# Where the low parts of the weights are made: two units on GpSimd, all others on VectorE

## Chip, cores and metric

The kernel runs on all 8 NeuronCores of one Trainium2 chip (two dies, cores 0 to 3 and 4 to 7). The metric is the device time in microseconds of the slowest core, as the median of several executions; lower is better. A core has TensorE (PE in the views), VectorE (DVE), ScalarE (ACT), GpSimd (POOL) and the queues that start transfers (SPq, ACTq, POOLq).

## What is computed

Two transformer-like blocks run one after the other on 512 tokens of width 1024. The first has 8 retention heads and 8 heads of sparse attention (compressed, selected and window branch); the second has a short convolution, block attention with 8 heads, cross attention to a memory of 256 rows, and a gated feed-forward of width 2816. Cut to the matrix products that matter here:

```python
h = rmsnorm(x, g_pre) * (1.0 + scale) + shift        # first_block
proj = h @ w_in                                      # 1024 x 3864, eight panels
...
blocks = t[:, cidx] + pe                             # compress
kc = jax.nn.silu(flat @ w1) @ w2
...
y = rmsnorm(mixed @ w_out, g_post); x = x + gate * y
...
k_m, v_m = jnp.split(mem_n @ w_mem_kv, 2, axis=-1)   # second_block
proj = h2 @ w_in_2
x = x + merged @ w_o
x = x + (jax.nn.silu(a) * b) @ w_down
```

All inputs and the result are float32.

## The kernel before

**Split operands.** A float32 product is done in TensorE's faster reduced type, with each operand split in two: a high part (the value rounded into type fp32r) and a low part (the value minus its high part). Every product is three matmuls, high times high, high times low, low times high (line 1153, `pj<-w_hi,a_hi`, `pj<-w_lo,a_hi`, `pj<-w_hi,a_lo`).

**Units.** The weights come as units of 512 rows by up to 512 columns, in a fixed order (`pl.units`). A unit is loaded by SyncE's queue into a raw buffer (`raw`), ScalarE makes its high part in two halves of 128x1024 (`high`, line 1446), then an engine makes its low part in two halves (`low`, line 855: one subtraction of two SBUF operands). Units 0 to 27 are those all cores compute for all 512 tokens: N1 (0, 1), N2 (2, 3), NQ (4, 5), RQ (6, 7), RK (8, 9), RV (10, 11), NG (12, 13), RG (14, 15), WO (16 to 19), MK (20, 21), MV (22, 23), K (24, 25), V (26, 27). From unit `OU` = 28 on each core computes only its own 64 tokens (and 4 before them). For units 0 to 27 raw, high and low buffers are double (`u % 2`).

**Beats and steps.** TensorE's program is a list of beats: one beat is one unit times one tile of 128 tokens, 12 matmuls. The first unit of a panel starts the sum, the second ends it, and after its beat j the result tile j is evacuated by VectorE or ScalarE. Between and in the middle of beats stand steps, which carry attention and transposes through four engines. For step k, TensorE does `scores(k)`, then `values(k-3)`, then `turn(k-2)` (transposes into bank `pt`); VectorE does `rows(k)` (row maxima, line 1980), `outputs(k-3)`, `take(k-2)`; ScalarE does `probs(k)` (exponentials, line 1499), then `take(k-2)` (a copy out of `pt`, line 1585). Each engine executes its list strictly in order, waiting on semaphores.

**Where the lows stand.** ScalarE makes the high part of unit u during the first beat of unit u-1: half 0 ahead of the steps in the middle of that beat, half 1 behind them; it has to wait for the end of unit u-2. On VectorE, the place for low parts is in the loop over beats, behind the evacuation and ahead of the steps at the beat's end. Before the change this place is used only for u >= 28. GpSimd has a list of its own: the low parts of units 0 to 27, the low parts of the normalised input (line 1047), of the sparse attention's keys (line 1094, 128x2048) and queries (line 1063), `gain_output` (line 1072, the product of the output projection with its gain), and the indirect DMA (line 1090) that gathers the core's own rows of the first block's result from DRAM. These stand in program order among the low parts.

**Who waits for a low part.** TensorE at the start of the unit and before its third row group; SyncE's queue, which may load unit u+2 only when both halves of unit u's low part are made.

The step kinds named below: `hid` is the hidden layer of the compression, 128 float32 matmuls of 64 columns (line 1210); it waits for VectorE's `cmv` (line 2010, eight additions) and for the weights `w1`, loaded by ScalarE's queue. Lines 1852, 1853, 1885 and 1892 to 1894 belong to VectorE's evacuation of N1, N2, NQ, RQ and RK; line 1797 is a product with reduction for the adaptive gains, 128x1024; lines 2096, 2097 and 2099 copy transposes out of `pt`.

Of the kernel before, what the change touches and what calls it, by code (L numbers as in the profile page):

```python
# [39 lines left out]
NT = S // P  # L40
# [557 lines left out]
def build(nc, t_in, x1_rows, out):  # L598
# [3 lines left out]
    NU = len(units)  # L602
    with ExitStack() as ctx:
# [6 lines left out]
        def sem(name):  # L610
            return ctx.enter_context(nc.semaphore(name))
# [178 lines left out]
        lo_dve_ready = sem("lo_dve_ready")  # L790
# [11 lines left out]
        lo_ready = sem("lo_ready")  # L802
# [31 lines left out]
        OU = pl.first_own_unit  # L834

        def query_halves(j):

            q = slice(P * j, P * j + P)
            even, odd = slice(0, DH), slice(DH, 2 * DH)
            for own, other, e in ((even, odd, 0), (odd, even, 1)):  # L840
                yield nqT[own, :, q], q_pair[own, e:H:2, q], q_pair[other, e:H:2, q]

        def wait_lo(eng, u, half):

            if u < OU:
                eng.wait_ge(lo_ready, 2 * u + half + 1)
            else:
                eng.wait_ge(lo_dve_ready, 2 * (u - OU) + half + 1)

        def low(V, eng, u, half):  # L850

            eng.wait_ge(hi_ready, 2 * u + half + 1)
            z = slice(2 * half, 2 * half + 2)
            hi, lo = hi_ring[pl.w_slot[u]], lo_ring[pl.w_slot[u]]
            return V.tensor_tensor(lo[:, z].rearrange("p k n -> p (k n)"), raw_ring[pl.raw_slot[u]][:, half],  # L855
                                   hi[:, z].rearrange("p k n -> p (k n)").bitcast(F32), ALU.subtract)
# [97 lines left out]
        with nc.Block() as block:  # L954
# [79 lines left out]
            @block.gpsimd  # L1034
            def _(pool):

                def lows(u):

                    for half in range(2):
                        low(nc.gpsimd, pool, u, half).then_inc(lo_ready, 1)  # L1040

                def h_low(n):

                    half, j = divmod(n, NT)
                    pool.wait_ge(stage_high, n + 1)
                    kt, q = slice(4 * half, 4 * half + 4), slice(P * j, P * j + P)
                    nc.gpsimd.tensor_tensor(a_lo[:, kt, q], stage[:, n % 4], a_hi[:, kt, q].bitcast(F32),  # L1047
                                            ALU.subtract).then_inc(h_taken, 1)

                lows(0)  # L1050
                for n in range(NT):
                    h_low(n)
                low(nc.gpsimd, pool, 1, 0).then_inc(lo_ready, 1)
                h_low(NT)
                low(nc.gpsimd, pool, 1, 1).then_inc(lo_ready, 1)
                for n in range(NT + 1, 2 * NT):
                    h_low(n)

                def query_lows(j):

                    pool.wait_ge(queries_high, j + 1)
                    for i, (value, part, _) in enumerate(query_halves(j)):
                        nc.gpsimd.tensor_tensor(part, value, part.bitcast(F32), ALU.subtract).then_inc(queries_split, 1)

                        pool.wait_ge(queries_split, 2 * j + i + 1)

                def gain_output(c, j):

                    wait_taken(pool, max(s["k"] for s in steps if s["kind"] == "gp"))
                    wait_evac(pool, [b["b"] for b in beats if b["name"] == "WO" and b["last"] and b["c"] == c][j])  # L1070
                    y, z = yo[:, j, 512 * c:512 * c + 512], slice(512 * c, 512 * c + 512)
                    nc.gpsimd.tensor_tensor(y, y, gp[:, z], ALU.mult).then_inc(y_gained, 1)

                for u in range(2, OU):
                    if u - 1 in units_of("WO")[1::2]:

                        c = units_of("WO").index(u - 1) // 2
                        low(nc.gpsimd, pool, u, 0).then_inc(lo_ready, 1)
                        gain_output(c, 0)
                        low(nc.gpsimd, pool, u, 1).then_inc(lo_ready, 1)  # L1080
                        for j in range(1, NT):
                            gain_output(c, j)
                    else:
                        lows(u)
                    if u == units_of("K")[0]:

                        pool.wait_ge(own_in, 32)
                        pool.wait_ge(x1_saved, 16 * NT)
                        pool.wait_ge(turned, count["turn"][max(s["k"] for s in steps if s.get("src") == "mem")])
                        nc.gpsimd.indirect_dma_start(x1o[0:R], None, x1_rows, bass.IndirectOffsetOnAxis(  # L1090
                            ap=own_token, axis=0)).then_inc(own_rows_in, 16)
                    if u == units_of("NQ")[1] + 1:
                        pool.wait_ge(keys_high, 1)
                        nc.gpsimd.tensor_tensor(k_lo, ncT, k_hi.bitcast(F32), ALU.subtract).then_inc(keys_split, 1)
                        pool.wait_ge(keys_split, 1)
                        for j in range(NT - 1):
                            query_lows(j)
                    elif u == units_of("NQ")[1] + 2:
                        pool.wait_ge(lo_ready, 2 * u + 2)
                        query_lows(NT - 1)  # L1100

            @block.tensor
# [645 lines left out]
            def _(dve):  # L1748
# [501 lines left out]
                for b in beats:  # L2250
                    for k in b["mid"]:
                        step(k)
                    evacuate(b)
                    for u in (pl.split_at.get(b["u"], []) if b["unit_first"] else []):
                        if OU <= u < NU:
                            for half in range(2):
                                low(V, dve, u, half).then_inc(lo_dve_ready, 1)
                    for k in b["steps"]:
                        step(k)
                    if b["name"] == "N2" and b["first"] and b["j"] < 3:  # L2260
                        gate_chunk(8 + b["j"])
                    if b["name"] == "NQ" and b["first"] and b["j"] == 0:
                        gate_chunk(11)
                    if b["name"] == "WY" and b["last"] and b["c"] == 1:

                        done(V.tensor_tensor(fold, ident[:, 0:OWN], ident[:, OWN:P], ALU.add), fold_ready, "fold")
                    if b["name"] == "K" and b["first"] and b["j"] == 0:
                        dve.wait_ge(own_in, 32)
                        V.tensor_copy(own_row, own_cst[0:R, O_ROW:O_ROW + 1])
                        done(V.tensor_copy(own_mask[0:R], own_cst[0:R, O_MASK:O_MASK + S]), mask_ready, "mask")  # L2270
# [48 lines left out]
```

## Time and profile before

| | |
|---|---|
| median of 3 executions | 844.64 us (843.5 to 847.99) |
| profiled execution, its own time | 842.17 us |
| span of the profiled slowest core (core 3) | 840.2 us |
| spans of the 8 cores | 828.2 to 840.2 us |
| mean granted TensorE clock, core 3 | 0.898 |
| VectorE low parts, GpSimd low parts of weights | 60, 56 |

A share of busy time is a mean over stages with different limits; the rows below are read stage by stage. In a row of the timeline, the bracket at its end is the idle time of that engine just before the row and what ended it.

### The profile page before, as it was taken

The numbers are of one execution on the slowest core, as the hardware profiler recorded it, in microseconds if no ns is written. First come the engines' busy times: TensorE is split into PE (matmuls) and PEld (weight loads), VectorE is DVE, ScalarE is ACT, GpSimd is POOL, SyncE is SP. The second block draws the span as 40 slices with busy tenths as digits, with TensorE's granted clock in tenths as the row PEclk, the third lists the DMA queues.
The fourth block names the chain that finished last, engine by engine and source line by source line (L and its number), as shares of the span: only waits on it lengthen the run. The fifth ranks groups of instructions, "written<-read, shape, count | busy, mean of one in ns | idle before, by whom it ended". The sixth has DMA issues, their size and how long they took to land.

```text
span 840.2 us, 10061 instructions; the slowest of 8 cores (828.2 to 840.2 us)
## 1 busy us (share of the span) xinstructions
PE 725.9 (86%) x3525; PEld 549.1 (65%) x3525; DVE 524.2 (62%) x980; ACT 387.9 (46%) x623; POOL 178.7 (21%) x86
## 2 busy tenths in 40 slices
PE   0376889899899899999999998979988989889785
PEld 0265769677777677778877886768644455466554
DVE  2697970567544555554543228514598669799996
ACT  2552110162234235353203467624658576597672
POOL 0256230372021022022202459642000000000000
PEclk9979775688789899999977999989999999899998
DMA  8994840110110110111001554362886769999960
GB/s 204 334 308 150 261 141 0 51 45 7 51 51 2 51 51 1 51 51 51 15 37 46 158 198 168 140 215 105 307 270 214 225 235 307 344 322 316 335 239 14
DMA packets 27234, 127.42 MB, mean 152 GB/s; under 512 B 3472, under 2 KB 8080, under 8 KB 16176
## 3 DMA queue, kind: packets, MB, share of 16 engines
q1 hardware_dynamic: 19808, 113.46, 40.3%
q10 hardware_dynamic: 7088, 13.03, 5.3%
q8 instruction: 29, 0.48, 0.2%
q0 software_dynamic: 288, 0.28, 0.1%
q14 instruction: 21, 0.17, 0.1%
HBM read 123.36 MB, written 2.36 MB: 150 GB/s over the span
## 4 chain that ended last, share of the span: by engine, by line
PE 54%; DVE 26%; DMA 6%; issue 6%; ACT 4%; POOL 2%; SPq 1%; DVEq 0%; ACTq 0%; POOLq 0%
PE pj L1153 30%; PE po L1400 5%; DVE a_lo L855 5%; DVE w_lo L855 5%; PE sc L1210 3%; DMA arena<-in_ada_t 3%; DVE arena L1797 3%; PE sc L1241 2%; PE pt L1357 2%; DMA arena<-in_b_gate 2%; PE po L1384 1%; PE sc L1240 1%; PE pt L1305 1%; DVE arena L1853 1%; DVE arena L1963 1%
## 5 line engine op out<-in xcount | busy, mean ns | idle before, releaser
L1153 PE MATMUL pj<-w_hi,a_hi 128*128 128x512 f32 (+2 forms) x492 | 213.3, 433 | 21.6 <-POOL a_lo L1047 11.9
L855 POOL TENSOR_TENSOR w_lo<-raw,w_hi 128x1024 fp32r<-128x1024 f32 x56 | 140.3, 2520 | 374.5 <-ACT w_hi L1446 374.4
L1153 PE MATMUL pj<-w_lo,a_hi 128*128 128x512 f32 (+2 forms) x492 | 201.5, 409 | 0.0
L1153 PE MATMUL pj<-w_hi,a_lo 128*128 128x512 f32 (+2 forms) x492 | 201.4, 409 | 0.0
L1153 PEld LDWEIGHTS pj<-w_hi,a_hi 128*128 128x128 f32 (+1 forms) x492 | 97.2, 198 | 43.5 <-issue 13.6
L1446 ACT ACTIVATE w_hi<-raw 128x1024 fp32r<-128x1024 f32 x82 | 83.9, 1053 | 64.3 <-PE pj L1153 56.4
L1153 PEld LDWEIGHTS pj<-w_hi,a_lo 128*128 128x128 f32 (+1 forms) x492 | 96.9, 197 | 25.4 <-issue 1.0
L1153 PEld LDWEIGHTS pj<-w_lo,a_hi 128*128 128x128 f32 (+1 forms) x492 | 97.5, 198 | 18.6 <-issue 0.6
L1499 ACT ACTIVATE arena<-sc,nmax 128x512 f32<-128x512 f32 (+5 forms) x76 | 40.7, 538 | 106.0 <-DVE nmax L1980 50.0
L1980 DVE TENSOR_REDUCE nmax<-sc 128x1 f32<-128x512 f32 (+5 forms) x76 | 36.2, 504 | 60.0 <-PE sc L1250 55.6
L855 DVE TENSOR_TENSOR a_lo<-arena,a_hi 128x1024 fp32r<-128x1024 f32 x56 | 65.9, 1220 | 0.6 <-ACT a_hi L1446 0.2
L1400 PE MATMUL po<-arena 128*128 128x64 f32 (+2 forms) x400 | 52.9, 278 | 11.5 <-ACT arena L1585 6.8
L1446 ACT ACTIVATE a_hi<-arena 128x1024 fp32r<-128x1024 f32 x56 | 56.5, 1050 | 7.2 <-PE pj L1153 3.4
L1400 PEld LDWEIGHTS po<-arena 128*128 128x128 f32 (+1 forms) x400 | 49.2, 193 | 15.7 <-issue 9.4
L1797 DVE CUSTOM_DVE_ANT_0 arena<-arena 128x1024 f32<-128x1024 f32 x24 | 41.1, 1749 | 16.8 <-DMA arena<-in_ada_t 16.5
L1153 PE MATMUL pj<-a_hi 128*68 128x512 f32 x100 | 41.9, 419 | 5.4 <-DVE a_lo L2149 5.4
L855 DVE TENSOR_TENSOR w_lo<-arena,w_hi 128x1024 fp32r<-128x1024 f32 x34 | 40.2, 1221 | 8.7 <-ACT w_hi L1446 8.4
L1153 PE MATMUL pj<-a_lo,a_hi 128*68 128x512 f32 x100 | 41.0, 410 | 0.0
L1446 ACT ACTIVATE w_hi<-arena 128x1024 fp32r<-128x1024 f32 x34 | 34.4, 1050 | 13.8 <-PE pj L1153 9.9
L1153 PE MATMUL pj<-a_hi,a_lo 128*68 128x512 f32 x100 | 40.7, 407 | 0.0
L1585 ACT ACTIVATE arena<-pt 128x512 f32<-128x512 f32 x40 | 23.9, 598 | 26.8 <-PE pt L1357 25.9
L855 DVE TENSOR_TENSOR w_lo<-raw,w_hi 128x1024 fp32r<-128x1024 f32 x26 | 30.7, 1222 | 8.9 <-ACT w_hi L1446 8.6
(273 smaller groups left out, 1091.0 us busy)
## 6 DMA issues: line engine op xcount, KB each, us to landing
raw<-in_weights SPq DMA_DIRECT2D x48, 1024.0 KB, 6.5
arena<-in_weights SPq DMA_DIRECT2D x45, 1024.0 KB, 9.7
arena<-in_ada_t SPq DMA_DIRECT2D x12, 1024.0 KB, 12.8
arena<-in_x SPq DMA_DIRECT2D x1, 2048.0 KB, 15.1
arena<-in_cmp_w_k ACTq DMA_DIRECT2D x1, 2048.0 KB, 11.6
arena<-in_cmp_w_v ACTq DMA_DIRECT2D x1, 2048.0 KB, 19.7
arena<-in_x ACTq DMA_DIRECT2D x1, 2048.0 KB, 13.3
x_rows<-arena ACTq DMA_DIRECT2D x4, 512.0 KB, 3.9
```

What stands on the lines that cost most here:

```text
L855: return V.tensor_tensor(lo[:, z].rearrange("p k n -> p (k n)"), raw_ring[pl.raw_slot[u]][:, half], hi[:, z].rearrange("p k n -> p (k n)") ...
L1153: mm = pe.matmul(dst, st[x], mv[y], start=b["first"] and i == 0 and z == 0, stop=b["last"] and i == last and z == 2)
L1210: mm = pe.matmul(dst[:, o:o + 64], w1[:, v, q, P * m:P * m + P], cmv[:, v, q].rearrange("p g n -> p (g n)"), start=q == 0, stop=q == 15)
L1240: pe.matmul(dst[:, o:o + w], q_pair[:, h, qs], k_hi[:, blk, 0:w], start=True, stop=False)
L1241: pe.matmul(dst[:, o:o + w], q_pair[other, h, qs], k_lo[other, blk, 0:w], start=False, stop=False)
L1357: mm = pe.transpose(pt[:, P * b:P * b + m], prob[0:m, k % 2, o + P * jb:o + P * jb + P], ident[0:m, 0:m])
L1400: mm = pe.matmul(po[0:m, w * i:w * i + w], probT[:, k % 2, P * b:P * b + m], v[:, jb], start=jb == 0, stop=jb == nb - 1)
L1446: A(hi_ring[pl.w_slot[u]][:, 2 * half:2 * half + 2].rearrange("p k n -> p (k n)"), raw_ring[pl.raw_slot[u]][:, half], ACT.Copy).then_inc(h ...
L1499: ins = A(prob[rows, k % 2, o:o + n], sc[k % 2][rows, o:o + n], ACT.Exp, bias=nmax[rows, k % 4, i:i + 1], accum_out=rsum[rows, k % 4, i:i ...
L1585: done(A(probT[:, k % 2], pt[:], ACT.Copy), taken_act, "t")
L1797: ins = V.tensor_tensor_reduce(out=ada_t[:, s, m], in0=ada_t[:, s, m], in1=crow, scale=1.0, scalar=0.0, op0=ALU.mult, op1=ALU.add, accum_o ...
L1980: ins = V.tensor_reduce(nmax[z, k % 4, i:i + 1], sc[k % 2][z, o:o + n], AX_X, ALU.max, negate=True)
```

## The change

`wait_lo` decides which semaphore says that a low part is ready. The bound between GpSimd's units and VectorE's moves from `OU` (28) to 2. GpSimd's program loses the low parts of units 2 to 27 (52 instructions), VectorE's gains them. The wait of GpSimd for its own low part ahead of the last query tile goes too.

```diff
         def wait_lo(eng, u, half):
 
-            if u < OU:
+            if u < 2:
                 eng.wait_ge(lo_ready, 2 * u + half + 1)
             else:
-                eng.wait_ge(lo_dve_ready, 2 * (u - OU) + half + 1)
+                eng.wait_ge(lo_dve_ready, 2 * (u - 2) + half + 1)
...
                         c = units_of("WO").index(u - 1) // 2
-                        low(nc.gpsimd, pool, u, 0).then_inc(lo_ready, 1)
-                        gain_output(c, 0)
-                        low(nc.gpsimd, pool, u, 1).then_inc(lo_ready, 1)
-                        for j in range(1, NT):
+                        for j in range(NT):
                             gain_output(c, j)
-                    else:
-                        lows(u)
...
                     elif u == units_of("NQ")[1] + 2:
-                        pool.wait_ge(lo_ready, 2 * u + 2)
                         query_lows(NT - 1)
...
                     for u in (pl.split_at.get(b["u"], []) if b["unit_first"] else []):
-                        if OU <= u < NU:
+                        if u < NU:
                             for half in range(2):
                                 low(V, dve, u, half).then_inc(lo_dve_ready, 1)
```

Lines behind the edit have numbers lower by 5 or 6 in the changed kernel. Three places show how the instructions move.

VectorE, first beat of unit 2, where `pt` is emptied between the last evacuation of N1 and the products of line 1797 (1791 now). Before:

```order
L1885 COPY arena<-arena 128x2x64
L1886 COPY arena<-pj 128x128
L2096 COPY arena<-pt 128x2x128
L2097 COPY arena<-pt 128x2x128
L1797 ISA arena,cols<-arena 128x1024
```

With the change:

```order
L1879 COPY arena<-arena 128x2x64
L1880 COPY arena<-pj 128x128
L2090 COPY arena<-pt 128x2x128
L2091 COPY arena<-pt 128x2x128
L855 TENSOR_TENSOR w_lo<-raw,w_hi 128x1024 x2
L1791 ISA arena,cols<-arena 128x1024
```

Two low halves (unit 3) now stand behind the copies out of `pt` and ahead of the products.

VectorE, in the attention steps, first beat of unit 11, whose result tile 0 of panel RV is evacuated by line 1905 (1899 now). Before:

```order
L1905 TENSOR_TENSOR arena<-pj,cst 128x512
L1980 TENSOR_REDUCE nmax<-sc 128x1
L2050 RECIPROCAL small<-rsum 128x2
L2054 SCALAR_TENSOR_TENSOR small<-glog,small 128x1
```

With the change:

```order
L1899 TENSOR_TENSOR arena<-pj,cst 128x512
L855 TENSOR_TENSOR w_lo<-raw,w_hi 128x1024 x2
L1974 TENSOR_REDUCE nmax<-sc 128x1
L2044 RECIPROCAL small<-rsum 128x2
L2048 SCALAR_TENSOR_TENSOR small<-glog,small 128x1
```

The low halves of unit 12 now stand between the evacuation and the row maxima that the exponentials wait for.

GpSimd, from the query tiles to the end of its program. Before:

```order
L855 TENSOR_TENSOR w_lo<-raw,w_hi 128x1024 x21
L1072 TENSOR_TENSOR arena<-arena,gp 128x512
L855 TENSOR_TENSOR w_lo<-raw,w_hi 128x1024
L1072 TENSOR_TENSOR arena<-arena,gp 128x512 x3
L855 TENSOR_TENSOR w_lo<-raw,w_hi 128x1024 x3
L1072 TENSOR_TENSOR arena<-arena,gp 128x512
L855 TENSOR_TENSOR w_lo<-raw,w_hi 128x1024
L1072 TENSOR_TENSOR arena<-arena,gp 128x512 x3
L855 TENSOR_TENSOR w_lo<-raw,w_hi 128x1024 x8
L1090 DMA arena<-x_rows,small 68x1024
L855 TENSOR_TENSOR w_lo<-raw,w_hi 128x1024 x6
```

With the change:

```order
L1063 TENSOR_TENSOR a_hi<-arena,a_hi 64x4x128 x8
L1072 TENSOR_TENSOR arena<-arena,gp 128x512 x8
L1085 DMA arena<-x_rows,small 68x1024
```

The gather (line 1090, now 1085) follows directly on the last gain; eight low halves that stood ahead of it are gone.

## Rows read from the trace of the kernel before

**Rows 1.** Page, part 1: busy time, share of the span and instructions of each engine.

```profile
PE 725.9 (86%) x3525; PEld 549.1 (65%) x3525; DVE 524.2 (62%) x980; ACT 387.9 (46%) x623; POOL 178.7 (21%) x86
```

**Rows 2.** Page, part 5: low parts; count, busy us, mean ns, idle before.

```profile
L855 POOL TENSOR_TENSOR w_lo<-raw,w_hi 128x1024 fp32r<-128x1024 f32 x56 | 140.3, 2520 | 374.5 <-ACT w_hi L1446 374.4
L855 DVE TENSOR_TENSOR w_lo<-raw,w_hi 128x1024 fp32r<-128x1024 f32 x26 | 30.7, 1222 | 8.9 <-ACT w_hi L1446 8.6
```

**Rows 3.** Timeline of TensorE, 60 to 165 us: two waits; start, duration, [idle before].

```profile
84.42 1.08 PE L1305 MATMUL pt<-cst,arena 128*128 128x128 f32 x4 [4.44 <-DVE arena L2097]
...
162.82 0.26 PE L1340 MATMUL pt<-cst,arena 64*128 64x64 f32 x1 [3.18 <-DVE arena L2167]
```

**Rows 4.** The chain that ended last: start, us, what.

```profile
123.64 27.54 PE sc L1210 x128
```

**Rows 5.** Groups of VectorE by form, 60 to 165 us: busy us, mean ns.

```profile
L1797 DVE CUSTOM_DVE_ANT_0 arena<-arena 128x1024 f32<-128x1024 f32 x8 | 12.7, 1627 | 0.1
L2010 DVE TENSOR_TENSOR arena<-arena,cols 128x248 f32<-128x248 f32 x8 | 6.0, 824 | 0.0
L1852 DVE TENSOR_TENSOR arena<-arena 128x16 f32<-128x16 f32 x8 | 5.9, 736 | 0.3
L1853 DVE TENSOR_TENSOR arena<-arena 128x16 f32<-128x16 f32 x8 | 5.8, 719 | 0.0
L1853 DVE TENSOR_TENSOR arena<-arena 128x64 f32<-128x64 f32 x2 | 4.8, 2396 | 0.0
L1885 DVE COPY arena<-arena 128x128 f32<-128x128 f32 x4 | 2.9, 733 | 0.1
```

**Rows 6.** Timeline of VectorE, 66 to 90 us.

```profile
68.99 2.38 DVE L1853 TENSOR_TENSOR arena<-arena 128x16 f32<-128x16 f32 x1
...
73.18 0.17 DVE L1853 TENSOR_TENSOR arena<-arena 128x16 f32<-128x16 f32 x1
73.39 0.23 DVE L1885 COPY arena<-arena 128x128 f32<-128x128 f32 x1
...
84.39 1.23 DVE L1797 CUSTOM_DVE_ANT_0 arena<-arena 128x1024 f32<-128x1024 f32 x1
```

**Rows 7.** Timeline of GpSimd, 60 to 165 us.

```profile
66.61 4.73 POOL L855 TENSOR_TENSOR w_lo<-raw,w_hi 128x1024 fp32r<-128x1024 f32 x2
```

**Rows 8.** Timeline in the attention steps: TensorE, ScalarE, VectorE.

```profile
277.21 1.08 PE L1400 MATMUL po<-arena 128*128 128x64 f32 x8 [1.81 <-ACT arena L1585]
...
331.65 1.06 ACT L1446 ACTIVATE w_hi<-raw 128x1024 fp32r<-128x1024 f32 x1
...
332.54 0.69 DVE L1980 TENSOR_REDUCE nmax<-sc 128x1 f32<-128x512 f32 x1 [0.21 <-DVE arena L1905]
```

**Rows 9.** Timeline of TensorE, 515 to 528 us.

```profile
518.29 0.50 PE L1153 MATMUL pj<-w_hi,a_hi 128*128 128x512 f32 x1 [1.50 <-POOL w_lo L855]
...
521.60 0.50 PE L1153 MATMUL pj<-w_hi,a_hi 128*128 128x512 f32 x1 [1.21 <-POOL w_lo L855]
...
526.75 0.66 PE L1325 MATMUL sc<-cst,arena 128*128 128x128 f32 x4 [2.13 <-DVE a_lo L2157]
```

**Rows 10.** Timeline of GpSimd, VectorE and TensorE, 540 to 558 us.

```profile
541.14 0.18 DVE L2232 RECIPROCAL small<-small 128x4 f32<-128x4 f32 x1 [0.43 <-ACT small L1559]
...
544.80 1.44 POOL L1090 DMA_INDIRECT arena<-x_rows,small  x1 [0.20 <-issue]
...
557.53 0.69 PE L1325 MATMUL sc<-cst,arena 68*128 68x68 f32 x4 [4.24 <-DVE arena L2227]
```

**Rows 11.** Stretches: length, busy us (x) of PE, PEld, DVE, ACT, POOL, PEclk, DMA share, GB/s.

```profile
116.00:120.00 4.00, 4.00 (x21) 3.36 (x19) 2.62 (x7) 1.21 (x2) 0.07 (x1) 0.81 0.03 10
120.00:124.00 4.00, 0.64 (x4) 0.40 (x3) 3.97 (x5) 2.94 (x2) 2.70 (x1) 0.66 0.00 0
146.00:150.00 4.00, 4.00 (x21) 4.00 (x20) 0.00 (x0) 0.00 (x0) 0.00 (x0) 0.50 0.00 0
664.00:668.00 4.00, 2.77 (x20) 1.69 (x20) 1.47 (x4) 3.80 (x8) 0.00 (x0) 1.00 0.97 287
```

## Prediction, made before the changed kernel had run

> **What bounds the kernel now.** I read the page first: TensorE is busy 725.9 us of a span of 840.2 [rows 1]. So there is little idle time to win, and what can be won must be found where TensorE waits. I then listed TensorE's waits, and for each what ended it. Elsewhere the waits stand in three places. From 66 to 124 us they end in VectorE: 4.44 us for a copy out of `pt` at 84.42 [rows 3]; after them `hid` starts at 123.64 and takes 27.54 [rows 4]. At 162.82 it waits 3.18 for VectorE again [rows 3]. From 515 to 558 us it waits 1.50 and 1.21 us for GpSimd's low part, 2.13 for VectorE [rows 9], and 4.24 for the rows that GpSimd's gather brings [rows 10].
>
> Why is VectorE late in the first place? Its groups by form tell it. The additions and copies of the rotation work on 16 to 64 elements; alone, one takes 0.17 us and the copy of line 1885 takes 0.23 [rows 6], but their means over the stretch are 0.736, 0.719, 2.396 and 0.733 [rows 5]. The subtraction at 68.99 lasts 2.38 us [rows 6], and ends at 71.37, where GpSimd's pair of low parts, 66.61 to 71.34, ends [rows 7]. The reader is to see that VectorE does not work in these 2.38 us: it is held until GpSimd's instruction is over. The row agrees with what the Trainium skill says (SBUF — State Buffer, section "Who interferes with whom"): a VectorE instruction with two SBUF inputs, or in a two-port mode, and a GpSimd instruction that reads SBUF share one pair of ports, and the one that comes second is blocked for the whole of the other's instruction.
>
> **The change part by part.**
>
> *Price of a low part.* 52 halves leave GpSimd (2.52 us each) and come to VectorE (1.222 us each) [rows 2]. That is 2.44 us of VectorE for each of 26 units, 63.5 us in all. Each unit also takes away up to two GpSimd instructions in which VectorE could be held.
>
> *Stretch A, up to `hid`.* VectorE is busy nearly without a break and TensorE waits for it, so its balance is TensorE's. Held time, as busy time less count times the duration alone: line 1852 5.9 - 8 x 0.17 = 4.5; line 1853 5.8 - 8 x 0.17 = 4.4; line 1885 2.9 - 4 x 0.23 = 2.0; line 1797 12.7 - 8 x 1.23 = 2.9 [rows 5, 6]. The eight additions of line 2010 take 6.0 in all; nothing shows one alone, so their held time lies between 0 and one GpSimd low part, 2.5 [rows 2]. I take 2.0, as the mean of 0.824 is far above what its 248 elements need beside 1.22 for 1024. Sum 15.8. Added ahead of `hid` are the low parts of units 2 to 5: 4 x 2.44 = 9.8. Balance 6.0 us earlier. Bounds: 4.0 (line 2010 not held) to 6.5. That the low of unit 3 stands behind the copies out of `pt` helps: TensorE's wait of 4.44 ends before it. The weights of `hid` must have landed too; VectorE's last product before their load comes earlier by part of the same gain, so I take this wait as covered.
>
> *Stretch B, after `hid`.* The two subtractions of 64 elements take 4.8 us; alone they are near 0.2 each by the 0.17 of 16 elements, so 4.4 is held time, behind the keys' low part of GpSimd. Without low parts in its list GpSimd makes the keys' low part before or under `hid`, where VectorE idles. Added is unit 6, 2.4. Balance 2.0 us earlier; bounds 0 and 3.2, the wait there [rows 3].
>
> *Stretch C, attention, units 7 to 14.* TensorE is nearly always busy. The low parts now stand ahead of the row maxima. Chain behind them: maxima, exponentials, ScalarE's copy out of `pt`, TensorE's `values`. Unit 12 is the open case: the second high half ends at 331.65 + 1.06 = 332.71, and the maxima started at 332.54 [rows 8]; two low parts from 332.3 move them to about 334.8, 2.2 us later. At 277.21 TensorE waited 1.81 [rows 8] where VectorE had been held, so cover ends at a lateness of about 2 us. But at half of the places the low parts only take the time in which VectorE was held by GpSimd's (line 1852 in panels RQ and RK), and at others VectorE was waiting for TensorE anyway. Nothing excludes either end: 0, or 8 x 2.44 = 19.5. I take 0.3 us a unit, 2.4 us later in all, since only unit 7, 12 and 13 of the eight places have neither cover.
>
> *Units 15 to 20.* In that stretch the timelines show no wait of TensorE that ends in VectorE; nothing is taken.
>
> *Stretch D, units 21 to 23.* GpSimd's four low parts made TensorE wait 1.50 + 1.21 us, and it waited 2.13 more for VectorE [rows 9], whose products over two SBUF inputs run beside them. All three end: 4.8. On VectorE three units come in, 7.3 us, against at most four low parts' worth of held time, 4 x 2.52 = 10.1 [rows 2]; I take 4.5 us earlier, bounds 2 and 4.8.
>
> *Unit 24.* The low parts stand ahead of the reciprocal at 541.14 [rows 10], and the second high half comes a microsecond later, so VectorE waits for ScalarE and then needs 1.22 more. TensorE's transposes of the memory keys stand behind it without cover: 2.0 us later, bounds 0 and 2.4.
>
> *Stretch F, the gather.* It stood behind the low parts of units 21 to 24 and started at 544.80; the rows that it brings made TensorE wait 4.24 at 557.53 [rows 10]. Now it follows on the last gain and on the store of the first block's rows, by my estimate some 16 us earlier against the work around it (and some 25 counted from the start, with what is gained before it). The wait ends: 4.2 us earlier, bounds 3 and 4.2.
>
> *Units 25 to 27.* Taken as hidden: behind the gather's wait TensorE's timeline shows none that ends in VectorE until the own part. The own-token part, from unit 28 on, is the same on every engine and shifts as a whole; its transfers start when its buffers come free, so they shift with it.
>
> Sum: -6.0 - 2.0 + 2.4 - 4.5 + 2.0 - 4.2 = -12.3 us. Against the profiled execution's own 842.17: 829.9. The median of the runs shown is 2.5 higher, 844.64, so **832**.
>
> **A second gain that I leave out of the sum.** `hid` keeps TensorE fully busy but at a granted clock of 0.50 of full speed, 1.2 GHz; in the 4 us before it TensorE is busy 0.64 us [rows 11]. The clock falls in that idle time and 27.54 us [rows 4] of float32 matmuls do not raise it. If the idle time ahead of `hid` shrinks enough, it could start and stay at 0.81, which it is granted from 116 to 120 us, before that idle time [rows 11]: 27.54 x 0.50 / 0.81 = 17.0, 10.5 us less. For it: at 664 to 668 us TensorE is busy 2.77 of 4, mostly with small float32 matmuls, and keeps 1.00 [rows 11]. Against: `hid` did not raise the clock, and all eight cores must keep it, since the slowest counts. The Trainium skill (TensorE: Matmul & The Clock Gate, "What's actually happening") says that the array's clock is throttled by default and that a recently busy array releases it; by that rule a shorter idle time ahead of `hid` could save the clock, and the sum would be 10.5 lower, 822.
>
> **Rivals.**
> 1. *`hid` keeps its clock*: 832 - 10.5 = 822. 15%.
> 2. *The keys' low part collides with line 2010.* GpSimd is free now when the keys' high part is done, and this comes near the end of the eight additions ahead of `hid`. If it gets in first, VectorE is held for up to 4.4 us just where it decides: 836. 10%.
> 3. *Only the tail counts*: the weights of `hid`, loaded beside raw units that now start earlier too, land no sooner, and A and B are worth nothing. 844.6 + 2.4 - 4.5 + 2.0 - 4.2 = 840. 7%.
> 4. *Slower: VectorE decides the attention.* Stretch C pays 2.44 us at each of eight places, 19.5 in place of 2.4: 832 + 17.1 = 849. It decides once the maxima come more than about 2 us later than TensorE can cover; the 1.81 us at 277.21 [rows 8] speaks for it, the 8 places' held time, which vanishes at the same time, against it. 8%.
>
> **Numbers.** 60% for the forecast and 15, 10, 7 and 8 for the rivals. The likeliest case's own range is 828 to 837, by the bounds of A to F. The range goes from rival 1 with a margin to rival 3: 820 to 841. About 0.5%, 4 us, is what a measurement of this kernel can tell from no change: faster by more than that 0.87, within it 0.05, slower 0.08.
>
> **What would show it.** In the changed profile: no VectorE subtraction of 16 elements above 0.3 us before `hid`; TensorE's wait of 4.44 below 2; `hid` starting near 117.5; its clock, 0.50 or not; the wait behind it below 1; the attention (166 to 480 us) 2 us longer and not more; no wait of TensorE between 515 and 531 us above 1; a new one of about 2 at the first transposes of MK; the gather's issue some 25 us earlier and no wait for it. The prediction is wrong if the attention stretch grows by over 8 us, or if `hid` does not start at least 4 us earlier.

## Result, and the profile after

The changed kernel takes 824.18 us (median of 10 executions) against 844.92 us of the kernel before in the same comparison. The ratio is 0.974, 95% interval 0.970 to 0.978: 21.9 us faster, between 18 and 25. Forecast were 832, range 820 to 841. The sign and most of the places came as forecast; the forecast's sum of 12.3 us is little more than half of what came. In some executions the cores of one die run at a lower granted clock and the time is some per cent longer; ratios compare executions without that, while a median is over all of them.

The page of the changed kernel, part 1 and the row of VectorE's low parts of `raw`:

```profile
PE 712.8 (87%) x3525; PEld 537.1 (65%) x3525; DVE 538.0 (66%) x1032; ACT 387.2 (47%) x623; POOL 51.3 (6%) x34
...
L855 DVE TENSOR_TENSOR w_lo<-raw,w_hi 128x1024 fp32r<-128x1024 f32 x78 | 92.7, 1226 | 21.4 <-ACT w_hi L1440 20.5
```

Against [rows 1]: GpSimd lost 127.4 us of work and VectorE gained only 13.8, although 52 halves at 1.22 us, 63.5 us, came to it. So some 50 us of VectorE's busy time before had been no work; the 63.5 us were not freed in full. The groups of VectorE by form, 60 to 165 us, say where; they answer to [rows 5]:

```profile
L1791 DVE CUSTOM_DVE_ANT_0 arena<-arena 128x1024 f32<-128x1024 f32 x8 | 9.5, 1220 | 0.1
L2004 DVE TENSOR_TENSOR arena<-arena,cols 128x248 f32<-128x248 f32 x8 | 4.0, 580 | 0.0
L1846 DVE TENSOR_TENSOR arena<-arena 128x16 f32<-128x16 f32 x8 | 1.4, 176 | 0.3
L1847 DVE TENSOR_TENSOR arena<-arena 128x16 f32<-128x16 f32 x8 | 1.3, 168 | 0.0
L1879 DVE COPY arena<-arena 128x128 f32<-128x128 f32 x4 | 0.9, 228 | 0.1
```

Held were 3.2 + 2.0 + 4.5 + 4.5 + 2.0 = 16.2 us; 15.8 were forecast. For line 2010, whose duration alone no row showed, 2.0 had been chosen between 0 and 2.5, and 2.0 it is.

TensorE's timeline at the places that the prediction names:

```profile
117.13 3.17 PE L1204 MATMUL sc<-arena 128*128 128x64 f32 x18 [1.75 <-DVE arena L2004]
...
152.80 0.25 PE L1334 MATMUL pt<-cst,arena 64*128 64x64 f32 x1 [0.96 <-DVE arena L2161]
...
168.91 3.27 PE L1210 MATMUL sc<-arena 128*128 128x64 f32 x16 [2.40 <-issue]
...
368.26 1.08 PE L1394 MATMUL po<-arena 128*128 128x64 f32 x8 [0.52 <-ACT arena L1579]
...
506.81 0.50 PE L1147 MATMUL pj<-w_hi,a_hi 128*128 128x512 f32 x1 [0.90 <-DVE w_lo L855]
...
512.31 0.66 PE L1319 MATMUL sc<-cst,arena 128*128 128x128 f32 x4 [0.65 <-DVE a_lo L2151]
...
531.00 0.66 PE L1299 MATMUL pt<-cst,arena 128*128 128x128 f32 x4 [1.83 <-DVE arena L2099]
...
541.06 0.41 PE L1319 MATMUL sc<-cst,arena 68*128 68x68 f32 x4
...
545.49 0.41 PE L1319 MATMUL sc<-cst,arena 68*128 68x68 f32 x4
...
601.68 0.46 PE L1290 MATMUL pt<-cst,arena 68*128 68x68 f32 x4 [1.88 <-DVE arena L1957]
```

The same instructions of the kernel before, as far as they are not in the rows ahead of the prediction:

```profile
179.14 2.24 PE L1216 MATMUL sc<-arena 128*128 128x64 f32 x16
...
381.90 1.08 PE L1400 MATMUL po<-arena 128*128 128x64 f32 x8 [0.53 <-ACT arena L1585]
...
543.09 0.66 PE L1305 MATMUL pt<-cst,arena 128*128 128x128 f32 x4 [0.34 <-DVE arena L2105]
...
564.22 0.41 PE L1325 MATMUL sc<-cst,arena 68*128 68x68 f32 x4
...
620.32 0.69 PE L1296 MATMUL pt<-cst,arena 68*128 68x68 f32 x4 [1.88 <-DVE arena L1963]
```

The difference between the two starts of one instruction is the lead that the changed kernel has won by there (core 3 in both, the slowest):

| instruction | before | changed | lead, us |
|---|---|---|---|
| first of `hid` | 123.64 | 117.13 | 6.5 |
| first scores behind `hid` | 179.14 | 168.91 | 10.2 |
| `values` in the attention | 381.90 | 368.26 | 13.6 |
| last ahead of the waits of [rows 9] | 516.17 | 505.31 | 10.9 |
| first behind them | 526.75 | 512.31 | 14.4 |
| transposes at unit 24 | 543.09 | 531.00 | 12.1 |
| transposes of the own rows | 557.53 | 541.06 | 16.5 |
| next transposes of the own rows | 564.22 | 545.49 | 18.7 |
| in the own-token part | 620.32 | 601.68 | 18.6 |
| end of the span | 840.2 | 820.7 | 19.5 |

The own-token part adds almost nothing, as forecast. Between `hid` and the attention comes what the sum had not: 7.1 us, where 2.0 - 2.4 were forecast. Of these, 0.9 are `hid` itself, 26.6 us long in place of 27.5. TensorE's waits there explain none of it: behind `hid` 2.2 us of wait went and 2.4 came in at 168.91, and between the first scores and 381.90 the waits were 10.0 us and are 10.2. It is TensorE's own work that is shorter, 21.5 us in place of 24.8 ahead of the first scores and 189.1 in place of 192.7 behind them, at a higher granted clock. From the attention to [rows 9], where TensorE never waits, 2.8 us are lost: there stand the retention steps with their small matmuls, and the granted clock from 390 to 470 us is 0.83 where it was 0.87.

The clock of these stretches on core 3 (columns as in [rows 11]): before, behind the wait at 162.82, and behind the wait for the gathered rows:

```profile
163.00:167.00 4.00, 4.00 (x13) 3.26 (x13) 1.89 (x8) 0.00 (x0) 0.00 (x0) 0.55 0.00 0
167.00:171.00 4.00, 4.00 (x19) 3.32 (x19) 2.55 (x7) 2.52 (x4) 0.77 (x1) 0.81 0.00 0
...
557.50:564.20 6.70, 6.67 (x22) 5.38 (x23) 0.44 (x1) 2.40 (x3) 2.08 (x1) 0.64 0.81 274
```

With the change, at the same work:

```profile
156.00:160.00 4.00, 4.00 (x21) 3.27 (x20) 2.53 (x7) 2.99 (x5) 0.95 (x1) 1.00 0.00 0
...
541.00:545.49 4.49, 4.49 (x23) 3.63 (x22) 1.74 (x3) 2.41 (x3) 0.00 (x0) 1.00 0.76 301
```

The granted clock in `hid`, core 0 and core 3 of the changed kernel (columns as in [rows 11]):

```profile
125.00:129.00 4.00, 4.00 (x38) 4.00 (x38) 0.00 (x0) 0.00 (x0) 0.00 (x0) 1.00 0.00 0
...
125.00:129.00 4.00, 4.00 (x20) 4.00 (x21) 0.00 (x0) 0.00 (x0) 0.00 (x0) 0.50 0.00 0
```

Core 0 went through `hid` at 1.00, which is 2.4 GHz, in 14.5 us, core 3 at 0.50, 1.2 GHz, in 26.6; both were idle for 1.75 us ahead of it. Of the eight cores two took 14.5, one 17.3 and five 25 to 27; before, all took 26.5 to 27.5, with 3.4 to 3.8 us idle ahead. So rival 1 came true on three cores of eight in this execution, and the time is that of the slowest. Rival 2 did not come: on all eight cores the keys' low part starts behind the end of the eight additions of line 2010, at most 0.3 us behind, and holds none of them (it starts at 117.05 on core 3).

### The profile page after: what moved, and what is told of

Read it like the earlier page. It is cut to its first block, busy times and chain, and to the rows that moved or that the text cites. A ratio compares the mean times of both kernels' runs of the same rounds, so it can differ in the third digit from the quotient of the medians.

```text
span 820.7 us, 10069 instructions; the slowest of 8 cores (803.2 to 820.7 us)
## 1 busy us (share of the span) xinstructions
PE 712.8 (87%) x3525; PEld 537.1 (65%) x3525; DVE 538.0 (66%) x1032; ACT 387.2 (47%) x623; POOL 51.3 (6%) x34
## 3 DMA queue, kind: packets, MB, share of 16 engines
HBM read 123.36 MB, written 2.36 MB: 153 GB/s over the span
## 4 chain that ended last, share of the span: by engine, by line
PE 54%; DVE 27%; issue 7%; DMA 5%; ACT 5%; SPq 1%; POOL 1%; DVEq 0%; ACTq 0%
PE pj L1147 30%; DVE w_lo L855 7%; PE po L1394 5%; DVE a_lo L855 5%; PE sc L1204 3%; DMA arena<-in_ada_t 3%; DVE arena L1791 3%; PE pt L1351 2%; PE sc L1235 2%; DMA arena<-in_b_gate 2%; PE po L1378 2%; PE po L1376 1%; DVE arena L1957 1%; PE sc L1234 1%; PE sc L1217 1%
## 5 line engine op out<-in xcount | busy, mean ns | idle before, releaser
L1147 PE MATMUL pj<-w_hi,a_hi 128*128 128x512 f32 (+2 forms) x492 | 208.8, 424 | 20.7 <-POOL a_lo L1047 12.8
L1147 PE MATMUL pj<-w_hi,a_lo 128*128 128x512 f32 (+2 forms) x492 | 197.8, 402 | 0.0
L1147 PE MATMUL pj<-w_lo,a_hi 128*128 128x512 f32 (+2 forms) x492 | 197.4, 401 | 0.0
L1147 PEld LDWEIGHTS pj<-w_hi,a_hi 128*128 128x128 f32 (+1 forms) x492 | 94.1, 191 | 42.5 <-issue 14.4
L1147 PEld LDWEIGHTS pj<-w_hi,a_lo 128*128 128x128 f32 (+1 forms) x492 | 93.8, 191 | 25.1 <-issue 0.9
L855 DVE TENSOR_TENSOR w_lo<-raw,w_hi 128x1024 fp32r<-128x1024 f32 x78 | 92.7, 1226 | 21.4 <-ACT w_hi L1440 20.5
L1147 PEld LDWEIGHTS pj<-w_lo,a_hi 128*128 128x128 f32 (+1 forms) x492 | 94.3, 192 | 18.3 <-issue 0.6
L1394 PE MATMUL po<-arena 128*128 128x64 f32 (+2 forms) x400 | 52.9, 278 | 14.4 <-ACT arena L1579 8.5
L1791 DVE CUSTOM_DVE_ANT_0 arena<-arena 128x1024 f32<-128x1024 f32 x24 | 35.6, 1519 | 17.9 <-DMA arena<-in_ada_t 17.7
L1072 POOL TENSOR_TENSOR arena<-arena,gp 128x512 f32<-128x512 f32 x8 | 11.1, 1393 | 318.6 <-ACT arena L1650 318.4
## 6 DMA issues: line engine op xcount, KB each, us to landing
arena<-in_ada_t SPq DMA_DIRECT2D x12, 1024.0 KB, 13.6
```

The lines of the kernel that those rows point to most:

```text
L1147: mm = pe.matmul(dst, st[x], mv[y], start=b["first"] and i == 0 and z == 0, stop=b["last"] and i == last and z == 2)
L1394: mm = pe.matmul(po[0:m, w * i:w * i + w], probT[:, k % 2, P * b:P * b + m], v[:, jb], start=jb == 0, stop=jb == nb - 1)
L1791: ins = V.tensor_tensor_reduce(out=ada_t[:, s, m], in0=ada_t[:, s, m], in1=crow, scale=1.0, scalar=0.0, op0=ALU.mult, op1=ALU.add, accum_o ...
```

## Experiments

Ratios are to the kernel before, run on the same chip in the same rounds, with 95% intervals; the changed kernel's is 0.974 (0.970 to 0.978), from its own comparison. Where an experiment is set against the changed kernel, the difference of the medians and that of the ratios need not agree, and both are given.

### The three parts alone: units 2 to 6, 7 to 20, 21 to 27

```diff
+        DVE_LOW = list(range(2, 7)) + list(range(OU, NU))
...
-                        if u < NU:
+                        if u < NU and u in DVE_LOW:
```

with `range(7, 21)` and `range(21, 28)` in the two others; the remaining low parts stand in GpSimd's list as before.

> Only the low parts of units 2 to 6 are made by VectorE; those of 7 to 27 stay on GpSimd. Theory: VectorE was held by GpSimd ahead of the matmuls named hid, so this part alone brings hid forward by the 6.0 us of the prediction and the wait behind it by 2.0, and by 2 to 4 us more where TensorE's granted clock falls less in shorter waits: 8 to 12 us faster than before. Rival (the gain sits in the tail and in the gather): within 3 us of before.

> Only the low parts of units 7 to 20 are made by VectorE. Theory: the row maxima stand behind the low parts and some of TensorE's waits grow, 2 to 5 us slower than before. Rival 1 (the middle gains too, since VectorE is no longer held in the attention): 1 to 4 us faster. Rival 2 (VectorE decides the attention): 15 us or more slower.

> Only the low parts of units 21 to 27 are made by VectorE, and the gather stands behind none of them. Theory: 4.5 us at units 21 to 23, 2.0 lost at unit 24, 4.2 at the gather and 2 more because TensorE's clock does not fall in a wait there: 6.7 to 9 us faster than before. Rival (these waits are made good later, at a transfer or in the own-token part): within 3 us of before.

Measured: 0.985 (0.976 to 0.993), 13 us faster; 0.999 (0.996 to 1.002), no change; 0.988 (0.979 to 0.996), 11 us faster. The sum, 24 us, is what the whole change brings, within the intervals. For the head 8 to 12 were expected, for the tail 6.7 to 9; both measured values lie above, but both intervals (6 to 20 and 3 to 18 us) hold what was expected. The middle was expected 2 to 5 us slower; measured is between 3.5 faster and 2 slower.

The first row of `hid` on TensorE with the wait ahead of it, of the head alone (core 3) and then of the middle alone (core 4):

```profile
114.72 5.59 PE L1211 MATMUL sc<-arena 128*128 128x64 f32 x33 [1.32 <-issue]
```

```profile
123.61 4.68 PE L1211 MATMUL sc<-arena 128*128 128x64 f32 x25 [3.38 <-issue]
```

Only the head moves `hid` (before: 123.64 [rows 4]). On the mean of the eight cores `hid` starts at 123.3 before, 114.0 with the head alone, 123.6 with the middle alone and 115.9 in the changed kernel.

### GpSimd held busy at the old places

```diff
+        idle = sb("idle", [P, CST], BF16)
...
+                    for half in range(2 if u < 7 else 0):
+                        pool.wait_ge(hi_ready, 2 * u + half + 1)
+                        for _ in range(2):
...
+                            nc.gpsimd.tensor_tensor(idle[:], cst[:], cst[:], ALU.subtract).then_inc(idle_done, 1)
```

The sister kernel has four `nc.gpsimd.memset(idle[:], 0.0)` in place of the two subtractions.

> The changed kernel, and GpSimd makes at the places of the old low parts of units 2 to 6 two subtractions of 448 elements each per half out of constants into a scratch tile that nobody reads; VectorE makes the real low parts. Theory (a GpSimd instruction that reads SBUF holds VectorE's two-input instructions and copies): the held time ahead of hid comes back, hid starts 8 to 16 us later than in the changed kernel, and the kernel is 8 to 18 us slower than the changed one. Rival (the gain comes from the low parts being made faster or sooner, and holding plays no part): the time of the changed kernel, within 2 us.

> The changed kernel, with four memsets of 448 bf16 elements on GpSimd at each place where the earlier experiment had two subtractions out of constants (units 2 to 6). Theory (it is GpSimd's reading of SBUF beside VectorE's two-input instructions that holds VectorE, not GpSimd being at work): VectorE's instructions of 16 elements ahead of hid stay below 0.3 us and the time is that of the changed kernel, within 3 us. Rival (any GpSimd instruction that touches SBUF holds it): hid starts later by the memsets' own time, and the kernel is 4 us or more slower than the changed one.

Measured: 839.94 us, ratio 1.001 (0.996 to 1.005), with subtractions, the whole gain gone; 830.06 us, 0.985 (0.980 to 0.991), with memsets, slower than the changed kernel by 6 us in the medians and 9 in the ratios, where no more than 3 was expected. With subtractions, TensorE's rows of `hid` and of the wait behind it:

```profile
124.24 4.17 PE L1214 MATMUL sc<-arena 128*128 128x64 f32 x24 [2.58 <-issue]
...
164.07 0.34 PE L1344 MATMUL pt<-cst,arena 64*128 64x64 f32 x1 [5.79 <-DVE arena L2171]
```

`hid` starts 7.1 us later than in the changed kernel (8.0 on the mean of the eight cores), and behind it TensorE waits 5.79 us in place of 0.96. VectorE's eight low halves ahead of `hid`, with subtractions on GpSimd and then with memsets:

```profile
L857 DVE TENSOR_TENSOR w_lo<-raw,w_hi 128x1024 fp32r<-128x1024 f32 x8 | 13.4, 1717 | 0.1
```

```profile
L857 DVE TENSOR_TENSOR w_lo<-raw,w_hi 128x1024 fp32r<-128x1024 f32 x8 | 9.4, 1221 | 0.1
```

That is 4.0 us held, and the groups of the short subtractions, copies and additions hold 3.8 more: 7.8 us, which is the lateness of `hid`. The subtractions produce nothing that anyone waits for and the low parts are still VectorE's, so ahead of `hid` the holding alone costs this: the rival, that the gain came from faster low parts, falls. The wait of 5.79 has another source, which the memsets show. At `hid` 8 to 16 us were expected, and what came is at or just below the lower end; in all 8 to 18 were expected, and it is 16 us by the medians and 23 by the ratios.

With memsets, TensorE (first fence), GpSimd (second) and VectorE (third):

```profile
115.93 4.36 PE L1214 MATMUL sc<-arena 128*128 128x64 f32 x25 [1.76 <-issue]
...
155.53 0.34 PE L1344 MATMUL pt<-cst,arena 64*128 64x64 f32 x1 [6.46 <-DVE arena L2171]
```

```profile
88.99 4.24 POOL L1083 MEMSET idle<- 128x448 bf16 x8 [8.76 <-ACT w_hi L1450]
...
144.56 2.06 POOL L1083 MEMSET idle<- 128x448 bf16 x4 [28.47 <-ACT w_hi L1450]
146.58 5.60 POOL L1099 TENSOR_TENSOR a_lo<-arena,a_lo 128x2048 fp32r<-128x2048 f32 x1
```

```profile
89.21 0.17 DVE L1856 TENSOR_TENSOR arena<-arena 128x16 f32<-128x16 f32 x1
89.30 0.17 DVE L1857 TENSOR_TENSOR arena<-arena 128x16 f32<-128x16 f32 x1
89.51 0.57 DVE L1896 COPY arena<-arena 128x128 f32<-128x128 f32 x1
...
146.56 6.70 DVE L857 TENSOR_TENSOR w_lo<-raw,w_hi 128x1024 fp32r<-128x1024 f32 x2
```

Under a run of memsets the two-input instructions take their 0.17 us, and `hid` starts at 115.93 and on the mean of the eight cores at 116.0, as in the changed kernel (115.9). This agrees with the Trainium skill (SBUF — State Buffer, "Who interferes with whom"), by which two SBUF inputs contend with a GpSimd instruction that reads SBUF and not with one that only writes it. The copy is held a little: it takes 0.57 in place of 0.23, beside memsets of 0.47 each. The loss comes from elsewhere: it is the prediction's stretch B by itself. The memsets of unit 6 wait for its high half, which comes behind `hid`; the keys' low part stands behind them in GpSimd's list and starts at 146.58 in place of 117.05, beside VectorE's two low halves. These take 6.70 us (2.36 in the changed kernel), and TensorE waits 6.46. With subtractions the keys' low part is late in the same way (it starts at 154.81), so that kernel pays for both: for what is held ahead of `hid`, and for the keys' low part behind it.

### VectorE's order: low parts behind the steps, or one half on each side

```diff
-                            for half in range(2):
+                            for half in range(2 if u >= OU else 1):
...
                     for k in b["steps"]:
                         step(k)
+                    for u in (pl.split_at.get(b["u"], []) if b["unit_first"] else []):
+                        if u < OU:
+                            for half in range(1, 2):
+                                low(V, dve, u, half).then_inc(lo_dve_ready, 1)
```

The diff is that of one half on each side; the other kernel has both halves of units 2 to 27 behind the steps.

> The changed kernel, with VectorE's low parts of units 2 to 27 behind the steps of the same beat in place of ahead of them. Theory: TensorE's waits that came in with the change (2.40 us at 168.91, 0.90 at 506.81, 1.83 at 531.00), where a copy stood behind a low part that waited for ScalarE's high half, go, and little else changes: 3 to 5 us faster than the changed kernel, 0.968 to 0.971 of before. Rival: the low parts now come too late for their unit's first product at several places, and the time is 2 to 6 us above the changed kernel.

> The changed kernel, with the first half's low part of units 2 to 27 ahead of the steps on VectorE and the second half's behind them. Theory: as for all low parts behind the steps, since it is the second half that VectorE waits for ahead of the copy: 3 to 5 us faster than the changed kernel. Rival: within 2 us of the changed kernel.

Measured: 822.35 us, 0.973 (0.965 to 0.981), with both halves behind, and 820.53 us, 0.969 (0.959 to 0.979), with one half behind. Both intervals hold the changed kernel's ratio; the medians speak for 2 and 4 us, and no more is shown.

The expectation had one of its places wrong. Unit 7's low part is made where the copy out of `pt` comes behind it in all three orders. VectorE in the changed kernel, and then with one half behind the steps (core 3 in both):

```profile
166.75 1.46 DVE L855 TENSOR_TENSOR w_lo<-raw,w_hi 128x1024 fp32r<-128x1024 f32 x1 [2.12 <-ACT w_hi L1440]
168.13 0.68 DVE L2097 TENSOR_SCALAR arena<-pt 128x512 f32<-128x512 f32 x1
```

```profile
166.27 1.45 DVE L855 TENSOR_TENSOR w_lo<-raw,w_hi 128x1024 fp32r<-128x1024 f32 x1 [2.13 <-ACT w_hi L1440]
167.65 0.68 DVE L2097 TENSOR_SCALAR arena<-pt 128x512 f32<-128x512 f32 x1
```

The second half waits for ScalarE, the copy stands behind it, and TensorE waits for the copy. How long goes with the granted clock and not with the order. TensorE on core 6 of the changed kernel, where the clock is 0.81, and then on cores 5 (0.81) and 3 (1.00) with one half behind:

```profile
158.41 1.79 PE L1210 MATMUL sc<-arena 128*128 128x64 f32 x12 [1.34 <-issue]
```

```profile
168.89 2.33 PE L1210 MATMUL sc<-arena 128*128 128x64 f32 x16 [1.34 <-issue]
```

```profile
168.43 3.65 PE L1210 MATMUL sc<-arena 128*128 128x64 f32 x16 [2.40 <-issue]
```

In both kernels it is 1.3 us on every core at 0.81 and 2.4 on every core at 1.00. What the order does change is the wait at unit 24's place, 1.83 at 531.00, which became 0.87 with one half behind; for it 0.54 at 505.20 and 1.18 at 545.84 came in. With both halves behind, a wait of 2.40 for a low part came in at 502.27 (0.90 in the changed kernel at that place) and one of 2.38 at 547.44: first halves come too late there.

### The gather held back

```diff
+                        pool.wait_ge(hi_ready, 2 * u + 2)
                         pool.wait_ge(own_in, 32)
                         pool.wait_ge(x1_saved, 16 * NT)
```

The second kernel waits for `2 * u + 4`, which is unit 25.

> The changed kernel, with one wait more on GpSimd ahead of the gather of rows: for both high halves of unit 24, behind whose low parts the gather stood before. Theory: the gather goes out some 12 us later, TensorE waits about 4 us for the rows and its clock falls after it: 4 to 6 us slower than the changed kernel, 0.979 to 0.981 of before. Rival (the rows are wanted later than that, and the tail's gain is the low parts' alone): within 1 us of the changed kernel.

> The changed kernel, with the gather held back until both high halves of unit 25 are done. With unit 24's it went out at 528.46 and TensorE did not wait; from the gather's issue to TensorE's transposes of the own rows before took 557.53 - 544.80 = 12.7 us, and they are due at about 541, so the last place without a wait is about 528.3. Behind unit 25's high halves it goes out near 532. Theory: TensorE waits 3 to 4.5 us and runs some matmuls at the lower clock after it: 4 to 7 us above the changed kernel, 2 to 5 above the kernel with the shorter delay. Rival (the rows are never awaited): the time of the shorter delay, within 1.5 us.

Measured: 826.14 us, 0.978 (0.971 to 0.984), and 826.32 us, 0.980 (0.975 to 0.986). In the changed kernel the gather goes out at 516.50, with the first delay at 528.46, with the second at 531.88. With the first, TensorE waits for nothing at the own rows, where about 4 us were expected: before, the gather stood behind unit 24's low parts too, and not only behind its high halves, so this delay is the shorter one. With the second:

```profile
544.77 0.69 PE L1320 MATMUL sc<-cst,arena 68*128 68x68 f32 x4 [3.90 <-DVE arena L2222]
```

3.90 us of wait for 3.6 us of lateness against 528.3. The mechanism is shown. Its price in the kernel's time is not: against the changed kernel both delays cost 2 us in the medians and 3 and 5 in the ratios, where 4 to 6 and 4 to 7 were expected, the intervals overlap, and between the two kernels with and without the wait the medians differ by 0.2 us.

### Filler matmuls ahead of `hid`

```diff
+                        for q in range(8):
+                            pe.matmul(dst[:, 0:P], ident, ident, start=True, stop=True)
                         pe.wait_ge(rows_ready, count["rows"][pl.cmv])
```

> The changed kernel, with eight matmuls of 128 columns (identity by identity) into the score bank just ahead of hid's waits on TensorE; hid overwrites them. In the changed kernel's profile TensorE idles 1.3 to 2.6 us there; hid took 14.5 us on two cores and 25 to 27 on five. Theory: the clock falls in that idle time, the filler keeps it up on every core, hid takes 14.5 to 17 us on all eight, and the kernel is 7 to 12 us faster than the changed one. Rival: hid's own matmuls let the clock fall on most cores whatever stands ahead: hid stays at 25 to 27 us on several cores and the time is that of the changed kernel, within 2 us.

> The kernel before, with fourteen filler matmuls of 128 columns on TensorE ahead of hid, where it idled 3.36 us; low parts as before. Theory: the clock at which hid runs depends on the idle time ahead of it alone, so hid falls from 27.5 to 14.5 to 17.2 us here too, and the kernel is 6 to 10 us faster than before. Rival (VectorE's late work behind hid takes it back, as TensorE waited 3.18 us for VectorE at 162.82 and VectorE is held by GpSimd there): hid is shorter, but the time is within 3 us of before.

> The changed kernel, with the second half's low part of units 2 to 27 behind the steps on VectorE, and eight filler matmuls ahead of hid on TensorE. Theory: both gains stand in different stretches and add up: 3.5 us for the order and 6 for the filler, 813 to 816. Rival: the slowest core is set by the lower granted clock in the attention by then, and the time is that of the filler alone, 817 to 819.

Measured: 817.98 us, 0.966 (0.959 to 0.972), for the changed kernel with filler; 839.77, 0.998 (0.995 to 1.002), for the kernel before with filler; 814.67, 0.965 (0.959 to 0.972), for filler and one half behind the steps. In all three `hid` takes 14.5 or 17.2 us on every core. The slowest core of the changed kernel with filler, in `hid`:

```profile
122.00:126.00 4.00, 4.00 (x33) 4.00 (x32) 0.00 (x0) 0.00 (x0) 0.00 (x0) 0.81 0.00 0
```

So the filler does what it should; the clock that `hid` begins with it keeps. In the changed kernel 9.5 us are won in `hid` on core 3, and 6 us (7 in the ratios) reach the time; 7 to 12 were expected. In the kernel before hardly any does, where 6 to 10 were expected: VectorE is still held behind `hid`, and there TensorE now waits longer. Its slowest core, 0:

```profile
152.92 0.34 PE L1342 MATMUL pt<-cst,arena 64*128 64x64 f32 x1 [5.12 <-DVE arena L2169]
```

On that core it was 4.14; on core 3 it was 3.18 [rows 3] and is 5.97. That takes back 1 to 3 of some 10 us. Core 0 is slow in later steps too: from 420 to 450 us its granted clock is 0.50 throughout, where core 3 of the same execution has 0.83 and ends at 817.2 against 836.2. The rival's number came true, its reason only in part, and where the rest went stays open. The last kernel is the fastest by its median, 814.67, 28 us below the kernel before's 842.85 in the same rounds, and within the 813 to 816 expected; against the filler alone its 3 us are not shown: 0.965 against 0.966.

## Why the prediction was right, and where it missed

**Price and holding: right.** VectorE's low part took 1.226 us (1.222 forecast), and held time was 16.2 us (15.8). No subtraction of 16 elements is above 0.3 us. The subtractions on GpSimd bring `hid`'s lateness back, memsets do not.

**Stretch A: right.** `hid` starts 6.5 us earlier on core 3 (6.0); on the mean of the eight cores it is 7.4, above the bound of 6.5.

**Stretch B: right.** TensorE's wait fell from 3.18 to 0.96, 2.2 us (2.0). The memsets show the mechanism: with the keys' low part behind `hid` again, the wait is 6.46.

**Stretch C: the size right, its mechanism only in part, the balance not borne out.** The waits of the stretch grew by 2.6 us, where 2.4 of lateness were forecast: 2.40 at 168.91, at unit 7, one of the three places named. But it is not the maxima that come late there, it is a copy behind a low part that waits for ScalarE, a pattern that the prediction saw at unit 24 only. At unit 12, its open case, a wait of 0.48 came in. The time does not show this lateness: alone, the middle measured 0.7 us faster, between 3.5 faster and 2 slower, and from the first scores to the last instruction ahead of [rows 9] TensorE needed 337.0 us before and 336.4 now.

**Stretch D and unit 24: right, D too large.** The lead grows from 10.9 to 14.4 us over D, 3.6 before rounding (4.5, bounds 2 to 4.8), and falls to 12.1 at unit 24, 2.3 lost (2.0), with a new wait of 1.83. 0.90 stays at 506.81: the low part there stands on VectorE behind a product that waits for GpSimd's gain.

**Stretch F: the wait right, its clock left out.** 4.24 us of wait went. The matmuls behind it gained half as much again: from the transposes of the own rows to the next ones TensorE needed 6.7 us before (557.53 to 564.22) and 4.4 now (541.06 to 545.49), since before, its granted clock was 0.64 behind the wait and is 1.00 now. F is 6.5, not 4.2.

**What the sum lacked is TensorE's clock.** It counts waits alone and lets the work keep its length. The prediction treated the clock only at `hid`, as an all-or-nothing rival of 10.5 us. Part of what was missed belongs to the waits, since TensorE works at 0.50 for some us behind them: 2.3 us behind the gather's, and about 1 behind the one at 162.82, where six matmuls took 2.7 us that take 1.7 at 0.81. The larger part does not. Of the 3.3 us by which the work between `hid` and the first scores is shorter, some 2 come from 1.00 in place of 0.81 all along, and the 3.4 us of the attention go with a mean clock of 0.94 in place of 0.90. No run shows that the change caused this larger part. As measured on core 3 the sum's terms add up to 6.5 + 2.2 - 2.6 + 3.6 - 2.3 + 4.2 = 11.6 us, against 12.3 forecast, and most of the other 7.9 is TensorE's work at another clock. That more than the waits comes is no chance of this one trace: the interval of 18 to 25 us over all executions leaves 12.3 out. The 820 at which its range begins was taken from rival 1, and that the measured 824 lies inside is luck in part: rival 1 gives 822, but the slowest core's `hid` still ran at 0.50.

**Open.** Core 3 gained 3.4 us more between the first scores and the attention's end at a higher granted clock: in the trace of the kernel before it is 0.81 from 172 to 212 us, as on the other cores of that die, and below 0.86 up to 259 us. On core 4, of the other die, which had 0.94 from 172 to 212 us, the lead is about the same ahead of this stretch and behind it (9.1 and 8.5 us), and it gains 8 us between 375 and 519 us instead, the waits of [rows 9] among them; small retention matmuls run there and the clock falls (0.72 from 420 to 450 us) though TensorE never waits. The two cores end with leads of 18.0 and 19.5 us. How much of this is the change's doing and how much the chance of the clock no run here separates.

## What to carry to other kernels

Two engines that read SBUF side by side can be less than two: here an instruction of 16 elements took 2.4 us in place of 0.17. Moving work onto the fuller engine freed 16 us of it ahead of `hid` for 10 that the work cost, and over the whole kernel 50 for 63. Look first for short instructions with long means, and for what the other engine does at that moment. Price a wait of TensorE at its length plus what the matmuls behind it lose by the clock, here half of it again at the gather. In an ordered list, look for an instruction that waits for another engine ahead of a copy that frees a bank: here it cost TensorE 2.4 us at unit 7 and 1.8 at unit 24. And before reading a difference between two traces as an edit's doing, compare cores at the same granted clock: the wait at unit 7 is 1.3 us at 0.81 and 2.4 at 1.00, whatever the order.

## What the hardware showed beside that

`hid`, 128 float32 matmuls of 64 columns, has one clock from its first microseconds to its end: 14.5 us at 1.00, 17.2 at 0.81, 25 to 27.5 where the clock falls to 0.50 at its start or stood there; at 0.50 it is fully busy for 26 us and does not bring the clock back. The idle time ahead of it does not decide alone: 1.75 us went with 14.5 on core 0 and with 25.1 on core 1 of one execution. With filler in that time it never fell to 0.50, on any of the 24 cores of the three kernels with filler.

The holding goes both ways: the keys' low part on GpSimd takes 4.5 us under `hid`, where VectorE idles, and 5.60 beside VectorE's subtractions in the kernel with memsets.
